# Level masks of the delta rule: one wide VectorE operation per chunk and lane in place of five on GpSimd

### What does this kernel compute?

```python
gc = jnp.cumsum(g.reshape(b, h, n, c), axis=-1)
decay = jnp.exp(jnp.where(incl, gc[..., :, None] - gc[..., None, :], -jnp.inf))
kb = k * beta[..., None]
a = jnp.where(strict, jnp.einsum('bhntd,bhnsd->bhnts', kb, k) * decay, 0.0)
t_inv = lax.linalg.triangular_solve(a + eye, jnp.broadcast_to(eye, a.shape),
                                    left_side=True, lower=True, unit_diagonal=True)
u = jnp.einsum('bhnts,bhnsv->bhntv', t_inv, v * beta[..., None])
w = jnp.einsum('bhnts,bhnsd->bhntd', t_inv, kb * jnp.exp(gc)[..., None])
...
def step(state, inp):
    u_n, w_n, qk_n, qg_n, kd_n, gl_n = inp
    v_new = u_n - jnp.einsum('bhtd,bhdv->bhtv', w_n, state)
    o = jnp.einsum('bhtd,bhdv->bhtv', qg_n, state) + jnp.einsum('bhts,bhsv->bhtv', qk_n, v_new)
    state = state * gl_n[..., None, None] + jnp.einsum('bhsd,bhsv->bhdv', kd_n, v_new)
    return state, o
```

### What was edited?

The masked copies get a buffer for every level. VectorE makes level 0's copy itself, at the head of `first_inverse`, and the copies of levels 1 to 5 in one operation of 5 x 256 elements for each chunk and lane, with both inputs broadcast. It does so for the first chunk behind the first inverses, and for chunk m + 1 behind the level-5 updates of chunk m. GpSimd makes none. TensorE waits once for all five.

```diff
--- before.py
+++ after.py
@@ -585,12 +585,13 @@
     B = [{n: new(f"{n}{d}", [P, 4, P]) for n in ("TTF", "QK", "ST")} for d in lanes]
     for d in lanes:
         B[d].update({n: new(f"{n}{d}", [P, 2, 4, P]) for n in ("EG", "DM")})
-        B[d].update({n: new(f"{n}{d}", [P, 2, 4, W]) for n in ("T", "TT", "LB", "AT")})
+        B[d].update({n: new(f"{n}{d}", [P, 2, 4, W]) for n in ("T", "TT", "AT")})
+        B[d]["LB"] = new(f"LB{d}", [P, L + 1, 4, W])
         B[d]["PP"] = new(f"PP{d}", [P, 4, W])
         B[d].update({n: per_head(spare[:, 2 * k + d, :]) for k, n in enumerate(("R", "VN"))})
         B[d].update({n: per_head(parked[:, 2 * k + d, :]) for k, n in enumerate(("KG", "QG", "KD", "SD"))})
         B[d].update({n: new(f"{n}{d}", [P, CH, 4]) for n in ("GCS", "NGC", "LD", "EL")})
-    kinds = ("small", "ngc", "ld", "mk", "gc", "m", "eg", "e", "kk", "at", "aq", "atb", "aqb", "lb", "tt0", "tc", "p", "pc", "dd", "t",
+    kinds = ("small", "ngc", "ld", "mk", "gc", "m", "eg", "e", "kk", "at", "aq", "atb", "aqb", "lb0", "lb", "tt0", "tc", "p", "pc", "dd", "t",
              "p6", "tcd", "d6", "ttf", "qk", "qkc", "qkm", "kg", "ks", "r", "vn", "vnc", "qg", "o", "oc", "oa", "kd", "st", "sd", "su")
     with signals.stage(*[f"delta_{n}{d}" for n in kinds for d in lanes]) as sems:
         S = {n: sems[2 * k:2 * k + 2] for k, n in enumerate(kinds)}
@@ -615,22 +616,6 @@
 
             @block.gpsimd
             def _(pool):
-                def level_mask(m, d, n):
-                    if n == 0:
-                        pool.wait_ge(S["atb"][d], m + 1)
-                        if m == 0:
-                            pool.wait_ge(S["mk"][0], 3)
-                        else:
-                            pool.wait_ge(S["p"][d], (m - 1) * L + 4)
-                    elif n == 1:
-                        if m:
-                            pool.wait_ge(S["p"][d], m * L)
-                    elif n == 2:
-                        pool.wait_ge(S["tt0"][d], m + 1)
-                    else:
-                        pool.wait_ge(S["p"][d], m * L + n - 2)
-                    pool.tensor_tensor(B[d]["LB"][:, n % 2], B[d]["AT"][:, m % 2], heads(MASK[:, d, n, :], 4), ALU.mult).then_inc(S["lb"][d], 1)
-
                 def keys_grown(m, d):
                     pool.wait_ge(S["eg"][d], m)
                     if m > 1:
@@ -666,24 +651,15 @@
                 for d in lanes:
                     last = pool.memset(B[d]["TTF"][SECOND[d], :, FIRST[d]], 0.0)
                 last.then_inc(S["mk"][0], 1)
-                for n in range(3):
-                    for d in lanes:
-                        level_mask(0, d, n)
                 for m in range(CH + 1):
                     j = m - 1
                     for d in lanes:
-                        if m < CH:
-                            level_mask(m, d, 3)
                         if m:
                             scores_masked(j, d)
                     for d in lanes:
-                        if m < CH:
-                            level_mask(m, d, 4)
                         if j > 0:
                             queries_grown(j, d)
                     for d in lanes:
-                        if m < CH:
-                            level_mask(m, d, 5)
                         if m and j < CH - 1:
                             keys_decayed(j, d)
                             if j:
@@ -691,10 +667,6 @@
                     if 0 < m < CH:
                         for d in lanes:
                             keys_grown(m, d)
-                    if m + 1 < CH:
-                        for n in range(3):
-                            for d in lanes:
-                                level_mask(m + 1, d, n)
 
             @block.tensor
             def _(pe):
@@ -730,7 +702,7 @@
                     last.then_inc(S["qk"][d], 1)
 
                 def level_p(m, d, n):
-                    pe.wait_ge(S["lb"][d], m * (L + 1) + n + 1)
+                    pe.wait_ge(S["lb"][d], m + 1)
                     if n == 1:
                         pe.wait_ge(S["tc"][d], m * L + 1)
                         if m:
@@ -739,7 +711,7 @@
                         pe.wait_ge(S["t"][d], m * L + n - 1)
                     for h in H4:
                         for rows in HALVES:
-                            last = pe.matmul(small(d, 0, 0)[rows, h, :], B[d]["LB"][rows, n % 2, h, :], B[d]["T"][rows, m % 2, h, :], start=True, stop=True)
+                            last = pe.matmul(small(d, 0, 0)[rows, h, :], B[d]["LB"][rows, n, h, :], B[d]["T"][rows, m % 2, h, :], start=True, stop=True)
                     last.then_inc(S["p"][d], 1)
 
                 def level_d(m, d, n):
@@ -987,7 +959,6 @@
                     dve.wait_ge(S["e"][d], m + 1)
                     dve.wait_ge(S["kk"][d], m + 1)
                     if m > 1:
-                        dve.wait_ge(S["lb"][d], (m - 1) * (L + 1))
                         dve.wait_ge(S["p6"][d], m - 1)
                     raw = per_head(bank(d, 1))
                     for rows in HALVES:
@@ -997,12 +968,24 @@
 
                 def first_inverse(m, d):
                     b = B[d]
-                    dve.wait_ge(S["lb"][d], m * (L + 1) + 1)
+                    dve.wait_ge(S["atb"][d], m + 1)
+                    if m == 0:
+                        dve.wait_ge(S["mk"][0], 3)
+                    dve.tensor_tensor(b["LB"][:, 0], b["AT"][:, m % 2], heads(MASK[:, d, 0, :], 4), ALU.mult).then_inc(S["lb0"][d], 1)
+                    dve.wait_ge(S["lb0"][d], m + 1)
                     dve.tensor_tensor(b["TT"][:, m % 2], heads(EYE[:, :], 4), b["LB"][:, 0], ALU.subtract).then_inc(S["tt0"][d], 1)
                     if m > 1:
                         dve.wait_ge(S["p6"][d], m - 1)
                     dve.wait_ge(S["tt0"][d], m + 1)
                     dve.transpose(row(b["T"][:, m % 2]), row(b["TT"][:, m % 2])).then_inc(S["tc"][d], 1)
+
+                def level_masks(m, d):
+                    b = B[d]
+                    if m:
+                        dve.wait_ge(S["p"][d], m * L)
+                    part = lambda ap: ap.rearrange("p h n -> p (h n)").unsqueeze(1).broadcast_to((P, L, 4 * W)).rearrange("p l (h n) -> p l h n", h=4)
+                    masks = MASK[:, d, 1:L + 1, :].unsqueeze(2).broadcast_to((P, L, 4, W))
+                    dve.tensor_tensor(b["LB"][:, 1:L + 1], part(b["AT"][:, m % 2]), masks, ALU.mult).then_inc(S["lb"][d], 1)
 
                 def level(m, d, n):
                     b = B[d]
@@ -1057,6 +1040,8 @@
                     decayed_keys(0, d)
                 for d in lanes:
                     first_inverse(0, d)
+                for d in lanes:
+                    level_masks(0, d)
                 for m in range(CH + 1):
                     j, levels, after = m - 1, m < CH, m + 1 < CH
                     if m:
@@ -1096,6 +1081,9 @@
                     if levels:
                         for d in lanes:
                             level(m, d, 5)
+                    if after:
+                        for d in lanes:
+                            level_masks(m + 1, d)
                     if m > 2:
                         add_output(j, 1)
                     if m and levels:
```

### Where does the old version spend its time?

The page is one execution under the profiler, slowest core; times in us unless marked ns, Lnnn a source line. Parts: engine busy times, 40 slices in busy tenths (PEclk is TensorE's granted clock), DMA queues, the critical chain, the costliest instruction groups (busy, mean ns, idle before and its releaser), DMA issues. The chain is left out here.

```text
span 3053.9 us, 40768 instructions
## 1 busy us (share of the span) xinstructions
PE 2895.9 (95%) x16854; PEld 2387.6 (78%) x16854; DVE 1478.1 (48%) x2014; ACT 1158.5 (38%) x1813; POOL 1008.4 (33%) x540
## 2 busy tenths in 40 slices
PE   6988998999999989989989999999898999999999
PEld 4788988878888767889878788887576767788887
DVE  4565557427616345655574376263493552441120
ACT  3562643323313236536433233132333652342232
POOL 2263021014534423630210145343342323344433
PEclk9999999999999999999999999999989999999999
DMA  5102201333423231022023334232522222333332
GB/s 163 37 22 69 70 1 57 96 104 90 120 73 100 66 111 56 3 69 70 1 70 93 100 90 118 75 102 57 121 69 58 77 62 78 94 94 94 95 90 76
DMA packets 419833, 235.81 MB, mean 77 GB/s; under 512 B 24020, under 2 KB 416706, under 8 KB 419010
## 3 DMA queue, kind: packets, MB, share of 16 engines
q1 hardware_dynamic: 419650, 233.20, 26.9%
HBM read 226.88 MB, written 6.29 MB: 76 GB/s over the span
## 5 line engine op out<-in xcount | busy, mean ns | idle before, releaser
L2014 POOL TENSOR_TENSOR WLO<-RAW,WHI 128x1024 fp32r<-128x1024 f32 (+1 forms) x205 | 533.6, 2608 | 984.6 <-ACT WHI L1895 984.6
L144 PE MATMUL PS<-HHI,WHI 128*128 128x512 f32 x2016 | 798.2, 396 | 24.3 <-POOL HLO L563 14.6
L145 PE MATMUL PS<-HLO,WHI 128*128 128x512 f32 x2016 | 790.4, 392 | 0.0
L146 PE MATMUL PS<-HHI,WLO 128*128 128x512 f32 x2016 | 790.2, 392 | 0.0
L144 PEld LDWEIGHTS PS<-HHI,WHI 128*128 128x128 f32 x2016 | 381.0, 189 | 118.2 <-POOL HLO L563 16.2
L145 PEld LDWEIGHTS PS<-HLO,WHI 128*128 128x128 f32 x2016 | 380.6, 189 | 83.1 <-issue 2.7
L146 PEld LDWEIGHTS PS<-HHI,WLO 128*128 128x128 f32 x2016 | 380.5, 189 | 82.2
L1895 ACT CAST WHI<-RAW 128x1024 fp32r<-128x1024 f32 (+1 forms) x208 | 227.4, 1098 | 550.1 <-PE PS L146 538.4
L2008 DVE TENSOR_TENSOR X<-X,PS 128x512 f32<-128x512 f32 x48 | 32.9, 687 | 372.4 <-PE PS L146 372.4
L144 PE MATMUL PS<-MHI,WHI 128*128 128x512 f32 x384 | 154.4, 402 | 16.0 <-DVE WLO L1967 11.1
L1991 DVE SCALAR_TENSOR_TENSOR ACC<-GP,PARS,ACC 128x512 f32<-128x512 f32 x88 | 162.8, 1850 | 3.1
(11 more groups left out here) (449 smaller groups left out, 5125.2 us busy)
## 6 DMA issues: line engine op xcount, KB each, us to landing
RAW<-in_w_up SPq DMA_DIRECT2D x88, 512.0 KB, 3.8
RAW<-in_w_in SPq DMA_DIRECT2D x82, 512.0 KB, 4.0
RAW<-in_w_mlp SPq DMA_DIRECT2D x64, 512.0 KB, 4.0
RAW<-in_w_down SPq DMA_DIRECT2D x32, 704.0 KB, 4.5
RAW<-in_w_in SPq DMA_DIRECT2D x20, 1024.0 KB, 5.3
RAW<-in_w_gate SPq DMA_DIRECT2D x32, 512.0 KB, 4.1
RAW<-in_w_out SPq DMA_DIRECT2D x24, 512.0 KB, 4.1
x_kept<-X SPq DMA_DIRECT2D x2, 2048.0 KB, 9.3
```

What stands on the lines that cost most here:

```text
L144: e.matmul(out, wh, xh, start=first and n == 0, stop=False)
L145: e.matmul(out, wh, xl, start=False, stop=False)
L146: last = e.matmul(out, wl, xh, start=False, stop=final and n == len(quads) - 1)
L2014: pool.tensor_tensor(slot(WLO, u), source(u), slot(WHI, u), ALU.subtract).then_inc(lo_s, 1)
```

### What were the times without the change?

| | |
|---|---|
| median of 3 runs | 3058.03 us (3057.94 to 3058.41) |
| the profiled execution's own time | 3055.75 us |
| its span | 3053.9 us |
| TensorE (PE) busy over the span | 2895.9 us (95%) |
| VectorE (DVE) busy | 1478.1 us (48%) |
| ScalarE (ACT) busy | 1158.5 us (38%) |
| GpSimd (POOL) busy | 1008.4 us (33%) |
| level masks (L632) | 96 operations, 713 / 726 / 912 ns shortest / median / longest |
| the first and the last of them start at | 156.1 and 1310.3 us |

### What did the forecast say?

The delta stage was taken as nearly bound by TensorE. Per layer, 2 + 2.7 + 0.5 + 1 - 2.5 = 3.7 us lost, 7.5 us for two layers, gave 3065.5 us, 8 in 10 between 3058.5 and 3072.

### What happened to the run time?

The edit cost 0.51% of the run time.

The changed kernel took 3071.97 us (median of 5 runs, 3070.89 to 3077.07), against 3058.03 us for the kernel before. The ratio is 1.0051, with a 95% interval of 1.0037 to 1.0066: it is slower by 0.51%, about 15.6 us. The two medians alone differ by 13.9 us; two of the changed kernel's five runs took about 3077 us. The profiled execution of the changed kernel took 3070.89 us, with a span of 3069.1 us, 15.2 us more than before. The changed kernel's five runs spread over 6.2 us, where the five runs of the kernel before spread over 1.6 us.

What follows compares the result with a forecast made beforehand.

Steps and rivals of the forecast that it cites:

- VectorE's prices: Delta stage: a 1280-wide mask operation costs VectorE an estimated 1.6 us, between 0.41 us (256-wide) and 1.96 us (1536-wide).
- First start: First chunk, level 1: TensorE's wait for masks grows from 3.0 to 5.7 us; 2 us per layer counted lost.
- Second start: Second chunk, level 1: two wide VectorE operations behind the last update delay TensorE; about 2.7 us lost per layer.
- Third and fourth start: Third and fourth chunk: TensorE has other work meanwhile; the delayed state update costs about 0.5 us per layer in all.
- The extra short operation ahead of the first inverse: VectorE's added short operation before the first inverse adds about 1 us per layer over three chunks.
- The return of 2.5 us: Matmuls idle for GpSimd's masks 3.9 us per layer; removing those masks was to return 2.5 us per layer.
- strongest way to a faster kernel: GpSimd's masks hold up levels 2 to 5 unrecorded; 5 us per layer more returns: 3055 us; faster by over 0.2%: 0.05.

### Why was the prediction right on the direction and wrong on the size?

The direction was forecast, and the place. The predicted 3065.5 us was too low: 7.5 us of loss were forecast, 14 by the medians and about 15.6 by the ratio were measured, and two of the five runs lay above the upper bound of 3072 us. Per layer, 3.7 us were forecast and 7.9 and 8.1 measured. Two terms make most of the gap: the 2.5 us that were to come back from GpSimd's masks (nothing came back), and the second chunk's start (2.7 us forecast, 4.6 and 4.0 measured, because the fall of TensorE's clock was left out).

**The main cause.** TensorE's first level of a chunk waits for all of its masks at once. In the first and the second chunk of each layer, nothing else lies between, so two wide VectorE operations of 1.48 us each stand on the chain; and behind the longer idle time TensorE ran at 1.2 instead of 2.4 GHz. Per layer, the first start lost 2.3 to 2.75 us and the second 4.0 to 4.6. With the second chunk's masks alone given back to GpSimd, the second start took what it had taken before, 4.65 us in both layers from level 5 of the first chunk to level 1 of the second, in place of 9.24 and 8.63. With level 1's mask made first in a small operation, the delta stages of the two layers ended 3.8 and 3.9 us sooner than in the changed kernel (3070.48 us, ratio 1.0035, which by times alone is not clear of the change); with TensorE fed with extra matmuls in the waits, 2.8 and 3.0 us sooner (3066.75 us, 1.0026). With both, the kernel took 3062.63 us, ratio 1.0012 to the kernel before, in place of 1.0051, although VectorE still made every mask.

**VectorE's prices.** The wide operation was estimated at 1.6 us from the two nearest sizes (the larger of them a mean over two shapes), and took 1.48 us. This was right, a little high.

**First start, 2 us per layer expected.** Measured 2.3 and 2.75 us. The size was about right, and one part of it was not foreseen: TensorE ran at half clock behind this wait, as it had in the kernel before, and with TensorE kept busy ahead of it 0.8 us came back.

**Second start, 2.7 us per layer expected.** This term was mis-sized: 4.6 and 4.0 us measured. The steps of the delay were right: the idle time of TensorE grew from 1.30 to 3.09 us, and the second lane started one wide operation behind the first. What the sum left out is that the wait has a second price. The granted clock from 180 to 184 us, around the end of the wait, was 0.50, where it had been 1.00. In the second layer it fell only behind the first lane's matmuls, and 0.6 us less was lost. With 2.3 us of matmuls whose results nothing reads in that wait, the granted clock stayed at 1.00 and 2.0 / 1.4 us came back, though the masks came no sooner. That leaves 2.6 us for the wait and the lanes, the predicted 2.7.

**Third and fourth start, 0.5 us expected; measured 0.9.** It lies at the third start alone. There the state's copies stand behind the wide operations in VectorE's order; both ran together from 210.07 to 211.35 us, and TensorE waited 0.6 us for the second. Before, TensorE did not have to wait for them there. This is read from the traces; no run isolates it.

**The extra short operation ahead of the first inverse, 1 us expected.** Measured 0.15 us from level 1 to level 5 of the first chunk in the first layer, and nothing in the second chunk. In the second layer 0.5 us was lost in the first chunk, but part of this is the clock: the granted clock was 0.50 until 1238 us, where in the kernel before, whose stage began 8 us sooner, it was back at 1.00 from 1227 us on. With extra matmuls in the waits the clock stayed at 1.00, and this stretch took 16.03 us in both layers, as in the first layer of the changed kernel, where its second layer took 16.87. VectorE does one operation more, but its subtraction takes 425 ns and not 619, since GpSimd is quiet. In both kernels in which GpSimd made the second chunk's masks again, the subtraction took 0.83 to 0.84 us and the level-5 update behind it came 0.9 us later, counted from VectorE's first masked copy for that chunk, than in the changed kernel.

**The return of 2.5 us for masks that no longer keep the matmuls waiting.** This step failed: nothing came back. The prediction took it from the 3.9 us per layer for which the matmuls sat idle for GpSimd's masks. They were one single wait, the one at the first start, and it was already in the sum as the starting point of that term; so it was counted twice. From level 1 to level 5 of the second chunk it took 18.64 us before and 18.63 after, and 17.75 us from level 1 to level 5 of the last chunk in both kernels. GpSimd's masks had been wholly hidden there. The prediction's strongest way to a faster kernel, 5 us per layer more from masks that held up the matmuls unnoticed, falls with it: there was no such time.

Corrected, the sum per layer is 2.3 to 2.75 at the first start, 4.0 to 4.6 at the second, 0.9 at the third and 0.15 to 0.5 in the first chunk between, with nothing returned: about 7.9 and 8.1 us.

Open is the wider spread of the changed kernel's runs, 6.2 us against 1.6; no trace shows a run at 3077 us. The clock's fall is not the same in each layer and execution. At the second start it made 0.6 us between the two layers. Outside the delta stages, at 472 to 477 us, in code that did not change, TensorE waited 1.27 and 0.4 us in the kernel before and stayed at 1.00; behind the same waits in the slowest run of the kernel with both remedies, 3067.08 us, it fell to 0.55, which cost 1.5 us. In all, that execution lost 6.9 us outside the two delta stages and 4.5 us in them. So a difference of a few microseconds between the times of two kernels is not all due to the edit, and the shares above go by the stages in the traces.

### What carries over to other kernels?

When small operations are merged into one wide operation, the consumer of the first piece waits for the last; look for the place where that consumer has nothing else to do, usually the first turns of a pipeline, and keep the first piece apart there. Price an idle gap of TensorE twice: the gap, and the half clock that can follow it (here up to 2.0 us at one place). Before counting a wait as a gain, see how many waits the total holds and whether one of them already stands in another term.

### What was not expected of the hardware?

The clock's fall did not follow from the length of the last wait alone. All the waits named here are those at the start of the second chunk. Behind a wait of 1.30 us, in the kernel before, the granted clock stayed at 1.00. Behind one of 2.02 us, with level 1's mask made first, which ended at 177.92 us, it soon fell (0.67 from 180 to 184 us). With the masks of the first two chunks made by GpSimd, a wait of 2.35 us left it at 1.00 in one layer and was followed by 0.59 in the other. In the changed kernel it was 0.50 around the end of the wait of 3.09 us in one layer, and in the other fell a little later. And 2.3 us of matmuls in a gap of some 3 us kept it at 1.00 in both layers, at the price of 112 more matmul instructions in the whole kernel, which was faster with them than without (ratios to the kernel before of 1.0026 and 1.0051).
